# Four long-convolution tiles on TensorE, two projections on rows without their norm, and 112-column logit matmuls

## The diff under test

Three parts. TensorE takes four tiles (4 to 7, eight halves) of the long convolution and VectorE two (0 and 2); the weight buffers still number six, so the last two matrices and the loads behind them wait for halves that are done. At the two borders (`raw_border`, `turn_raw`) the rows of `h` are turned as they are, the gain is multiplied in when they are split, the spins and `norm_rows` go, and `rstd` is spread over the columns by a matmul with a diagonal (`spread_rstd`); VectorE multiplies each result of the projection by it, ahead of ScalarE's Silu or Sigmoid. The logit matmuls write 112 columns, of which eight are read.

```diff
-DVE_TILES, MADE_TILES, PE_TILES = [0, 2, 4], [1, 3], [5, 6, 7]
-SLICED = 5
+DVE_TILES, MADE_TILES, PE_TILES = [0, 2], [1, 3], [4, 5, 6, 7]
+SLICED = 4
...
-DVE_ORDER = tap_order(DVE_TILES, [0, 18, 33])
+DVE_ORDER = tap_order(DVE_TILES, [0, 18])
...
+WIDE = 112
...
         def load(sp, k, src, turn=0):
             if isinstance(turn, int) and U_PW2 <= RAW * turn + k < U_PW2 + RAW:
-                sp.wait_ge(half_done, RAW * turn + k - U_PW2 + 1)
+                q = RAW * turn + k - U_PW2
+                sp.wait_ge(half_done, q + 1 + (RAW if q + RAW < HALVES else 0))
...
             for q in range(HALVES):
                 k = U_PW2 + q
-                sp.wait_ge(lo_done, k - RAW + 1)
+                if q < RAW:
+                    sp.wait_ge(lo_done, k - RAW + 1)
+                else:
+                    sp.wait_ge(half_done, q - RAW + 1)
... ScalarE
-            squares(1)
-            turned_hi(1, 4)
+            def raw_border(n, b0, weights):
+                act.wait_ge(res_added, 4 * n - 2)
+                act.activation(xs[:, 0, :], h[:, 0, :], ACT.Square, accum_out=ss[:, 0:1]).then_inc(sq_done, 1)
+                for c in range(KD):
+                    if c % 2 == 0:
+                        act.wait_ge(turned, 4 * n + c // 2 + 1)
+                    ins = act.activation(xT_hi[:, T * c:T * (c + 1)], ps[:, b0 + c // 2, T * (c % 2):T * (c % 2 + 1)],
+                                         ACT.Copy, scale=vecT[:, c, weights:weights + 1])
+                    if c % 2:
+                        ins.then_inc(raw_hi, 1)
+                act.wait_ge(res_added, 4 * n)
+                act.activation(xs[:, 1, :], h[:, 1, :], ACT.Square, accum_out=ss[:, 1:2]).then_inc(sq_done, 1)
+            raw_border(1, 4, V_FFN)
...
-                act.wait_ge(unit_done, RAW * i + k + 1)
-                act.activation(up_s[m % 3], ps[:, 2 * (m % 3), :], ACT.Silu).then_inc(up_silu, 1)
+                act.wait_ge(up_scaled, 3 * i + m + 1)
+                act.activation(up_s[m % 3], up_s[m % 3], ACT.Silu).then_inc(up_silu, 1)
... pointwise pass j
-                act.wait_ge(unit_done, U_PW1 + 2 * j + 2)
-                if j >= 2:
-                    act.wait_ge(glu_done, 2 * (j - 1))
+                if j == 0:
+                    act.wait_ge(rstd_spread, 2)
+                    act.activation(rstd_cols, ps[:, 3, 0:T], ACT.Copy).then_inc(rstd_cols_in, 1)
+                act.wait_ge(pw_scaled, j + 1)
                 for m in range(2):
                     c = 2 * j + m
-                    act.activation(sg[j % 2][:, T * m:T * (m + 1)], ps[:, 5 + 2 * (j % 2), T * m:T * (m + 1)],
+                    act.activation(sg[j % 2][:, T * m:T * (m + 1)], sg[j % 2][:, T * m:T * (m + 1)],
                                    ACT.Sigmoid, bias=vecT[:, c, V_BB:V_BB + 1]).then_inc(sg_done, 1)
...
             copy_half(2)
             copy_half(3)
+            for q in range(4, HALVES):
+                copy_half(q)
             tick(U_PW2 - 1)
-            copy_half(4)
-            copy_half(5)
-            copy_sum(4)
... VectorE
-            norm_rows(1)
-            turned_lo(1, 4)
-            tick(U_UP - 1)
+            def raw_border(n, b0, weights, k):
+                for c in range(KD):
+                    if c % 2 == 0:
+                        dve.wait_ge(raw_hi, 4 * (n - 1) + c // 2 + 1)
+                    dve.scalar_tensor_tensor(xT_lo[:, T * c:T * (c + 1)], ps[:, b0 + c // 2, T * (c % 2):T * (c % 2 + 1)],
+                                             vecT[:, c, weights:weights + 1], xT_hi[:, T * c:T * (c + 1)].bitcast(F32),
+                                             ALU.mult, ALU.subtract).then_inc(raw_lo, 1)
+                tick(k)
+                dve.wait_ge(rstd_ready, 2 * n + 2)
+                for t in range(TT):
+                    ins = dve.tensor_scalar(rstd_diag[:, P * t:P * (t + 1)], ident, rstd[:, t:t + 1], None, ALU.mult)
+                ins.then_inc(diag_ready, 1)
... pointwise pass j, behind the taps and splits of the pass and ahead of its two gate_tile
+                dve.wait_ge(unit_done, U_PW1 + 2 * j + 2)
+                dve.tensor_tensor(sg[j % 2].rearrange("p (a t) -> p a t", a=2),
+                                  ps[:, 5 + 2 * (j % 2), :].rearrange("p (a t) -> p a t", a=2), both,
+                                  ALU.mult).then_inc(pw_scaled, 1)
+                dve.tensor_tensor(pa.rearrange("p (a t) -> p a t", a=2),
+                                  ps[:, 4 + 2 * (j % 2), :].rearrange("p (a t) -> p a t", a=2), both,
+                                  ALU.mult).then_inc(pw_read, 1)
... TensorE
-            spin(9, 7)
-            turn_stream(1, 4)
-            spin(2, 0)
+            def turn_raw(n, b0):
+                for t in range(TT):
+                    for c in range(KD):
+                        if c % 4 == 0:
+                            pe.wait_ge(res_added, 4 * (n - 1) + 2 * t + c // 4 + 1)
+                        ins = pe.transpose(ps[:, b0 + c // 2, T * (c % 2) + P * t:T * (c % 2) + P * (t + 1)],
+                                           h[:, t, P * c:P * (c + 1)], ident)
+                        if t == TT - 1 and c % 2:
+                            ins.then_inc(turned, 1)
+            def spread_rstd(n, bank):
+                pe.wait_ge(diag_ready, n)
+                pe.matmul(ps[:, bank, 0:T], ones, rstd_diag, start=True, stop=True).then_inc(rstd_spread, 1)
+            turn_raw(1, 4)
...
-            spin(9, 0)
-            turn_stream(2, 0)
+            turn_raw(2, 0)
...
             for q in range(HALVES):
-                if q == 4:
-                    pe.wait_ge(half_copied, 2)
-                if q == 5:
-                    pe.wait_ge(conv_copied, 1)
+                if q in (4, 6):
+                    pe.wait_ge(half_copied, q - 2)
                 half_tile(q)
...
-                    ins = pe.matmul(ps[:, 5, E * t:E * (t + 1)], hT[:, t, c, :], router[:, c, :],
+                    ins = pe.matmul(ps[:, 5, P * t:P * t + WIDE], hT[:, t, c, :], router_wide[:, E * c:E * c + WIDE],
```

More of the change, by code:

```diff
@@ L67, with slot_fills @@
 DENSE = U_PW2 + N_PW2
-assert HALVES == RAW and P * SHIFTS == UNIT
+assert P * SHIFTS == UNIT
+def slot_fills(k):
+    return k // RAW + (0 if k < U_PW2 else 1 if (k - U_PW2) % RAW >= HALVES - RAW else 2)
 CHUNKS = FE // 512
@@ L83 @@
 V_GAIN = V_DW + CONF_K
-NV = V_GAIN + 1
+V_FFN = V_GAIN + 1
+V_MIX = V_FFN + 1
+NV = V_MIX + 1
 LEVELS = 8
@@ L131, in build_program @@
         vecT = sb("vecT", [P, KD, NV])
-        router = sb("router", [P, KD, E])
+        router_wide = sb("router", [P, KD * E + WIDE - E])
+        router = router_wide[:, 0:KD * E].rearrange("p (k e) -> p k e", k=KD)
         ss = sb("ss", [P, TT])
@@ L192, in build_program @@
         sg = [work[:, 4352:4864], work[:, 4864:5376]]
+        rstd_cols = work[:, 5376:5632]
+        rstd_diag = work[:, 5632:5888]
+        pa = work[:, 5632:6144]
         zz = [work[:, 512 * i:512 * (i + 1)] for i in range(4)]
@@ L242, in build_program @@
         rstd_ready = sem("rstd_ready")
+        diag_ready = sem("diag_ready")
+        rstd_spread = sem("rstd_spread")
+        rstd_cols_in = sem("rstd_cols_in")
+        up_scaled = sem("up_scaled")
+        pw_scaled = sem("pw_scaled")
+        pw_read = sem("pw_read")
         xs_ready = sem("xs_ready")
@@ L247, in build_program @@
         xh_done = sem("xh_done")
+        raw_hi = sem("raw_hi")
+        raw_lo = sem("raw_lo")
         xl_done = sem("xl_done")
@@ L287, in build_program @@
         up_mul = sem("up_mul")
+        up_read = sem("up_read")
         up_hi = sem("up_hi")
@@ L347, in split_hi @@
         def split_hi(act, k, turn=0):
-            act.wait_ge(landed[k % RAW], 16 * turn + 16 * (k // RAW + (2 if k >= U_PW2 else 1)))
+            act.wait_ge(landed[k % RAW], 16 * turn + 16 * (slot_fills(k) + 1))
             if k >= SPLIT:
@@ L396, in half_sum @@
         def half_sum(q):
-            return ps[:, (3, 3, 4, 4, 3, 0)[q], P * (q % 2):P * (q % 2 + 1)]
+            return ps[:, 3 - q // 2 % 2, P * (q % 2):P * (q % 2 + 1)]
         def step_of(order, c):
@@ L424, in _ @@
                     sp.wait_ge(unit_done, 1)
-                    for r, v in ((V_BDW, od_b_dw), (V_LNG, od_ln_g), (V_LNB, od_ln_b), (V_GAIN, od_norm_ffn)):
+                    for r, v in ((V_BDW, od_b_dw), (V_LNG, od_ln_g), (V_LNB, od_ln_b), (V_GAIN, od_norm_ffn), (V_FFN, ev_norm_ffn),
+                                 (V_MIX, od_norm_mix)):
                         sp.dma_start(vec_rows[r:r + 1, :], v[0:1, :]).then_inc(vec_in, 16)
@@ L512, in norm @@
             def norm(n):
-                if 0 < n < 4:
-                    pool.wait_ge(xs_ready, 4 * n)
+                if n == 1:
+                    pool.wait_ge(xs_ready, 4)
+                if n == 2:
+                    pool.wait_ge(diag_ready, 1)
+                if n == 3:
+                    pool.wait_ge(diag_ready, 2)
                 for t in range(TT):
@@ L563, in _ @@
```

(121 more changed lines are left out.)

## What the kernel has to compute

```python
def rmsnorm(x, g):
    return x * lax.rsqrt(jnp.mean(x * x, axis=-1, keepdims=True) + EPS) * g

def swiglu(h, w1, w3, w2):                      # layer 0: h = h + swiglu(rmsnorm(h, ev_norm_ffn), ...)
    return (jax.nn.silu(h @ w1) * (h @ w3)) @ w2

def conformer_conv(h, w_pw1, b_pw1, w_dw, b_dw, ln_g, ln_b, w_pw2, b_pw2):
    u = jax.nn.glu(h @ w_pw1 + b_pw1, axis=-1)  # layer 1, on rmsnorm(h, od_norm_mix)
    u = causal_depthwise_conv(u, w_dw) + b_dw   # 31 taps, 1024 channels
    u = jax.nn.silu(layernorm(u, ln_g, ln_b))
    return u @ w_pw2 + b_pw2

def moe_swiglu(h, w_router, w1, w3, w2):        # layer 1, on rmsnorm(h, od_norm_ffn)
    logits = hf @ w_router                      # 1024 x 8, then the top two of eight experts
    ...
```

## Where the time went without the edit

| what | value |
|---|---|
| median of 3 runs | 1439.53 us (1438.9 to 1441.17) |
| profiled execution, its own time | 1440.91 us |
| its span | 1439.1 us |
| PE busy | 1422.4 us (99%) |
| VectorE (DVE) busy | 1184.2 us (82%) |
| ScalarE (ACT) busy | 938.2 us (65%) |
| GpSimd (POOL) busy | 139.6 us (10%) |
| chain that ended last | PE 94%, DVE 4%, ACT 1%, issue 1% |

### Its profile

One profiled execution on the slowest core, in us unless ns is written; L12 is line 12 of the kernel. 1 busy time (PEld: TensorE's weight loads), 2 busy tenths in 40 slices (PEclk: granted clock), 3 DMA queues, 4 the chain that ended last, 5 costly groups with the idle time before them and its releaser, 6 DMA issues.

```text
span 1439.1 us, 18711 instructions
## 1 busy us (share of the span) xinstructions
PE 1422.4 (99%) x7630; PEld 1221.6 (85%) x7631; DVE 1184.2 (82%) x942; ACT 938.2 (65%) x740; POOL 139.6 (10%) x166
## 2 busy tenths in 40 slices
PE   9999999999999999999999999999999999999997
PEld 8998999989978788888888888888888888888885
DVE  7676655447986998998999899899889989988996
ACT  6444444436755777777777777777777777777774
POOL 1311651002940000000000000000000000000000
PEclk9999999999999999999999999999999999999999
DMA  9744876554464999999999999999999999999993
GB/s 299 231 147 140 262 257 218 190 191 143 164 211 154 338 368 377 369 358 358 352 353 367 383 353 368 354 357 352 376 374 360 355 354 363 361 370 381 351 367 134
DMA packets 206069, 437.55 MB, mean 304 GB/s; under 512 B 8559, under 2 KB 53999, under 8 KB 205214
## 3 DMA queue, kind: packets, MB, share of 16 engines
q1 hardware_dynamic: 203486, 427.95, 83.6%
q0 software_dynamic: 2496, 8.39, 1.6%
HBM read 428.98 MB, written 7.34 MB: 303 GB/s over the span
## 4 chain that ended last, share of the span: by engine, by line
PE 94%; DVE 4%; ACT 1%; issue 1%; POOL 0%; POOLq 0%; DVEq 0%; ACTq 0%
PE ps L1354 29%; PE ps L1356 28%; PE ps L1355 28%; DVE ps L1110 2%; PE ps L1742 2%; PE ps L1436 1%; PE ps L1420 1%; DVE w_lo L357 1%; PE ps L1667 1%; PE ps L1666 1%; PE ps L1615 0%; PE ps L1412 0%; PE ps L1681 0%; PE ps L1682 0%; ACT w_hi L352 0%
## 5 line engine op out<-in xcount | busy, mean ns | idle before, releaser
L357 DVE TENSOR_TENSOR w_lo<-raw,w_hi 128x2048 fp32r<-128x2048 f32 x397 | 917.3, 2316 | 168.2 <-ACT w_hi L352 166.4
L352 ACT ACTIVATE w_hi<-raw 128x2048 fp32r<-128x2048 f32 x397 | 760.1, 1917 | 235.2 <-PE ps L1356 233.8
L1354 PE MATMUL ps<-w_hi,xT_hi 128*128 128x512 f32 (+1 forms) x960 | 373.8, 389 | 1.6 <-DVE w_lo L357 1.6
L1356 PE MATMUL ps<-w_hi,xT_lo 128*128 128x512 f32 (+1 forms) x960 | 367.8, 383 | 0.0
L1355 PE MATMUL ps<-w_lo,xT_hi 128*128 128x512 f32 (+1 forms) x960 | 367.1, 382 | 0.0
L1354 PE MATMUL ps<-w_hi,act_hi 128*128 128x512 f32 x592 | 231.8, 392 | 0.0
L1355 PE MATMUL ps<-w_lo,act_hi 128*128 128x512 f32 x592 | 230.6, 389 | 0.0
L1356 PE MATMUL ps<-w_hi,act_lo 128*128 128x512 f32 x592 | 230.5, 389 | 0.0
L1354 PEld LDWEIGHTS ps<-w_hi,xT_hi 128*128 128x128 f32 x960 | 180.5, 188 | 37.8 <-DVE w_lo L357 2.7
L1356 PEld LDWEIGHTS ps<-w_hi,xT_lo 128*128 128x128 f32 x960 | 180.4, 188 | 36.2
L1355 PEld LDWEIGHTS ps<-w_lo,xT_hi 128*128 128x128 f32 x960 | 180.7, 188 | 33.4
(11 more groups left out here) (231 smaller groups left out, 940.9 us busy)
## 6 DMA issues: line engine op xcount, KB each, us to landing
raw<-in_od_moe_w SPq DMA_DIRECT2D x336, 1024.0 KB, 7.3
raw<-in_ev_ffn_w SPq DMA_DIRECT2D x33, 1024.0 KB, 5.3
raw<-in_ev_w_in SPq DMA_DIRECT2D x13, 1024.0 KB, 11.8
raw<-in_od_w_pw SPq DMA_DIRECT2D x12, 1024.0 KB, 5.2
conv_mats<-mat_ring POOLq DMA_DIRECT2D x24, 256.0 KB, 4.7
raw<-conv_mats SPq DMA_DIRECT2D x6, 1024.0 KB, 4.8
raw<-in_ev_w_out SPq DMA_DIRECT2D x4, 1024.0 KB, 5.2
h<-in_x SPq DMA_DIRECT2D x2, 512.0 KB, 3.7
```

Source lines behind the costliest of these rows:

```text
L352: act.activation(hi_unit(k), raw[:, k % RAW, :], ACT.Copy).then_inc(hi_done, 2 if k == U_PW2 + 1 else 1)
L357: dve.tensor_tensor(lo_unit(k), raw[:, k % RAW, :], hi_unit(k).bitcast(F32), ALU.subtract).then_inc(lo_done, 2 if k == U_PW2 + 1 else 1)
L1354: pe.matmul(into, a_hi, b_hi, start=start, stop=False)
L1356: return pe.matmul(into, a_lo, b_hi, start=False, stop=stop)
```

## Timing with the edit

The edit hardly moved the run time (+0.46%).

The changed kernel takes 1447.13 us (median of 9 runs, 1445.83 to 1451.44), beside 1440.66 us for the kernel before on the same chip: a ratio of 1.0046, with a 95% interval of 1.0037 to 1.0055. So it is 6.5 us slower. The profiled execution took 1447.15 us, its span is 1445.3 us. PE is busy for 1422.7 us (98%), VectorE for 1193.3 us, and the chain that ended last now reads PE 83%, DVE 5%, ACT 5%, issue 5%, where TensorE alone had 94%.

The account below looks back on a forecast made before the run. TensorE was taken to bound the kernel nearly everywhere, VectorE being last only in the long convolution. The terms, 4.9 + 2.7 + 2.0 - 5.6 - 3.1 = +0.9 us, gave 1440.4 us, no change that counts; range 1434 to 1446.

Parts of the forecast that it names:

- Two more halves on TensorE, 7.2 us: Long convolution: tile 4 moved from VectorE costs TensorE two more halves of 3.60 us each, 7.2 us.
- Less the 2.3 us by which TensorE had been ahead of VectorE: End of the long convolution: the old lag of 2.3 us comes off 7.2, so TensorE ends it 4.9 us later.
- 2.7 us more wait for the last pointwise unit: Pointwise passes: VectorE's two multiplications per pass, some 0.62 us each, delay gates, products and splits; TensorE waits 2.7 us more.
- the spreading matmul: At the borders: the first spreading matmul costs 0.4 us, taken off the 3.0 us gained at each of two borders.
- A stall of 2.0 us ahead of the fifth half: Last pass: ScalarE sits behind VectorE's taps, its copies of the first halves come late, and the fifth half stalls 2 us.
- Borders, 5.6 us gained: Two borders: TensorE restarts near 2.6 us instead of 6.6; 3.0 us gained at each, less 0.4, gives 5.6.
- Logits, 3.1 us gained: Routing: if wide matmuls avoid the 0.50 clock, counts, spins and first gathers shorten by about 3.1 us.
- The rival, a fallen clock at both borders (1446 us): Both borders: without spins the clock falls as in routing, taking back 5.6 us, 1446 us; chance of slower 0.32.
- GpSimd's sums ending just before TensorE: End of the long convolution: GpSimd's sums should end just before TensorE; no size given.

## Afterwards

### Why the prediction was wrong

The forecast was 1440.4 us, no change that counts; measured were 1447.1 us, 6.5 us more than before. The main cause of the measured outcome is that the long convolution ends later on both engines that can end it. In the changed kernel TensorE ends it, and the largest term there is the fourth tile, two more halves of 3.6 us: the last half ends at 415.7 us instead of 405.7. With four tiles on TensorE, the old borders and wide logits the kernel took 1445.65 us, and with wide logits alone 1438.10, so the tile alone costs 7.5 us, more than the whole loss. The new borders, forecast as a gain, cost as much on the same base: with the old division of the convolution 1445.45 us, or 7.4 us, most of it in slow gates on VectorE. Together they cost 9.8 us, and the wide logits give back 3.0. So undoing either part alone gains only about 2 us (1.0046 less 1.0031 of 1441 us, with intervals that overlap).

- **Two more halves on TensorE, 7.2 us: held.** The halves took 28.75 us instead of 21.60 wherever nothing interrupted them.
- **Less the 2.3 us by which TensorE had been ahead of VectorE: failed.** With the tile moved alone, the statistics did follow the halves within 0.5 us instead of 2.3. But eight halves hold the six weight buffers longer: the second unit of the second projection could be loaded only behind the eighth half and landed at 418.08 us, its split and a table load delayed ScalarE's Silu, and TensorE waited 1.3 us for it. From the first half to the second projection it took 6.6 us longer, so only 0.6 of the 2.3 us came back.
- **2.7 us more wait for the last pointwise unit, because VectorE's multiplications delay a split: the mechanism held, place and size were off.** Ahead of the seventh of the eight units TensorE waited 3.5 us for a split where it had waited 1.3, so 2.2 us more. Behind this wait some 15 matmuls started every 0.21 us instead of 0.12, with a mean granted clock of 0.72 in the 6 us around them, which is 1.4 us that the sum lacked. The passes up to the halves grew by 4.5 us, with the spreading matmul (forecast 0.4) among them.
- **A stall of 2.0 us ahead of the fifth half: held**, with 1.72 us, on ScalarE's copies.
- **Borders, 5.6 us gained: this is the step that failed most.** TensorE did restart 3.7 us earlier at each border (2.92 us after the stream instead of 6.64, forecast near 2.6). But at the first one the dense block took the gain back, and the sum had nothing for that: from the end of the stream to the end of the block it took 193.3 us before, and 191.2 to 194.4 us in five kernels with the new border, 192.8 in the mean. So 0.5 us were left of the 2.6 that the sum counted there. VectorE's multiplications there stand between a split and Silu, and ScalarE's next split behind Silu; TensorE, which never waited in the block before, waited 0.4 to 2.0 us for splits. These waits are only a part of the 1.6 to 4.8 us by which the block grew; the rest is not traced. With only the second border put back, the kernel took 1444.90 us, as fast as with both put back (1445.65) within the uncertainty. At the second border the gain went into the passes behind it: 3.7 us earlier, then 4.5 us more up to the halves. On top of the tile both borders with their waits were forecast to gain 0.9 us (5.6 less 2.7 and 2.0) and cost about 2.
- **The gates were not in the sum at all.** The multiplication by `rstd` moved the gates' first factor from PSUM to SBUF. Beside GpSimd's additions a gate then took 0.7 to 0.9 us instead of 0.34 to 0.36. With the convolution divided as before, both new borders cost 7.4 us (1445.45 against 1438.10); with the factor written back to PSUM that kernel took 1439.17 us, 5.9 us less. In the changed kernel VectorE has slack behind the gates, so this costs little there directly.
- **Logits, 3.1 us gained: held.** Alone they gave 3.0 us, and the granted clock stayed at 1.0 where it had been 0.5.
- **The rival, a fallen clock at both borders (1446 us), named nearly the right time by luck, for a wrong reason**: behind both borders the matmuls start every 0.12 to 0.16 us, at a granted clock of 1.00. The clock fell in the passes instead, behind the wait of 3.5 us.
- **GpSimd's sums ending just before TensorE: held.** They ended 3.0 us ahead of the halves; with nearly all of the last two halves left out, TensorE waited 3.8 us for them and the kernel gained only 2.4 us.

The tile and the borders don't add: 7.5 us and 7.4 us alone, 9.8 us together (1.0046 less 0.9978 of 1441 us). With the tile on TensorE the halves end the stage, and VectorE waits 10.45 us for them; with the tile on VectorE the gates and taps do, at 415.80 us, and the halves are done at 411.4. Each part lengthens an engine that the other part leaves with slack. What is not settled is how much of the changed kernel's loss its slow gates still hold, by way of Sigmoid, products and copies, since that kernel was not run with its gates from PSUM.

### What to carry to other kernels

Where two engines end a stage within 2 or 3 us of each other, moving work from one to the other buys at most the old lag, and whatever waits for buffers or for a third engine behind the stage can eat that too; price the move as the whole added time first. A restart that comes earlier is a gain only if the units behind it are fed as fast as before: look at what now stands between a split and the next one. When an intermediate moves from PSUM to SBUF, look at who reads it, and at what GpSimd does in that time.

### What was not expected of the hardware

- The gates, VectorE's instructions with two tensor operands, slowed only if both operands lay in SBUF and GpSimd was adding from SBUF at the time: 0.34 us for 64x128 with GpSimd at rest, 0.7 to 0.9 us beside its 0.73 us additions, and 0.34 to 0.36 us beside them with one operand in PSUM. The contiguous 128x256 form, with both in SBUF, took 0.48 us ahead of GpSimd's additions and up to 1.0 us beside them. The Trainium skill, "SBUF — State Buffer", section "SBUF: two separate sides", says that VectorE with two SBUF inputs and a GpSimd operation that reads SBUF contend for one pair of ports, that whichever starts first has it for its whole instruction, and that the other blocks. The traces agree that a gate is held until an addition is done: each of the fourteen slow 64x128 gates of the changed kernel ends about 0.15 us after one. Which of the two started first they don't settle: one slow gate is recorded as starting at 396.00 us, 0.02 us ahead of its addition.
- 32 records of matmuls of 8 columns, with TensorE recorded as busy throughout, are followed by a granted clock of 0.50 (1.2 GHz) in routing; the same 32 at 112 columns take 3.72 us instead of 3.64 and are followed by 1.00 (2.4 GHz), which is worth 3.0 us of the kernel.
- After a wait of TensorE of 3.48 us the matmuls started every 0.21 us for some 3 us before they were back at 0.12; after the waits of 0.72 us at the borders, and after one of 1.27 us in the kernel before, they started every 0.12 us from the second on.
